# Expert loops of ScalarE and VectorE: hinted back edge, and the usual branch laid out first

**Profiler page.** The page is one execution under the profiler, slowest core; times in us unless marked ns, Lnnn a source line. Parts: engine busy times, 40 slices in busy tenths (PEclk is TensorE's granted clock), DMA queues, the critical chain, the costliest instruction groups (busy, mean ns, idle before and its releaser), DMA issues.

```text
span 1792.0 us, 21601 instructions
## 1 busy us (share of the span) xinstructions
PE 1676.0 (94%) x7944; PEld 1366.2 (76%) x7945; DVE 1308.4 (73%) x1211; ACT 964.9 (54%) x940; POOL 93.2 (5%) x102
## 2 busy tenths in 40 slices
PE   4999997999979999889999989899998989999996
PEld 3877886788868778777878868787787877878884
DVE  7997676777678556667878878687886868855445
ACT  2344564434333445646757767677676776744332
POOL 1015020000000311100000000000000000000000
PEclk9999998999989999979999999999999999999998
DMA  8995436787329434366978979698796978955500
GB/s 333 361 334 197 157 121 251 307 310 279 118 95 381 148 141 141 117 282 229 363 277 336 343 266 368 257 346 333 287 368 254 357 282 328 373 190 188 188 24 25
DMA packets 64761, 450.51 MB, mean 251 GB/s; under 512 B 9107, under 2 KB 9107, under 8 KB 10517
## 3 DMA queue, kind: packets, MB, share of 16 engines
q1 hardware_dynamic: 63956, 449.27, 66.4%
q0 software_dynamic: 704, 0.05, 0.0%
HBM read 448.24 MB, written 1.05 MB: 251 GB/s over the span
## 4 chain that ended last, share of the span: by engine, by line
PE 88%; DVE 6%; issue 4%; ACT 1%; DMA 1%; DVEq 0%; SPq 0%; POOL 0%; ACTq 0%; POOLq 0%
PE ps L767 25%; PE ps L768 24%; PE ps L769 24%; PE ps L1106 2%; PE ps L870 2%; PE ps L1113 1%; PE ps L924 1%; DVE w_lo L1188 1%; PE ps L926 1%; PE ps L927 1%; PE ps L810 1%; PE ps L958 1%; DMA X<-in_x_dram 1%; PE ps L949 1%; DVE nat L1203 1%
## 5 line engine op out<-in xcount | busy, mean ns | idle before, releaser
L1188 DVE TENSOR_TENSOR w_lo<-raw_a,w_hi 128x2048 fp32r<-128x2048 f32 x189 | 434.3, 2304 | 205.3 <-ACT w_hi L511 153.9
L1188 DVE TENSOR_TENSOR w_lo<-raw_b,w_hi 128x2048 fp32r<-128x2048 f32 x186 | 425.5, 2291 | 92.8 <-ACT w_hi L511 92.3
L511 ACT ACTIVATE w_hi<-raw_a 128x2048 fp32r<-128x2048 f32 x189 | 360.4, 1911 | 148.0 <-DMA raw_a<-in_stream_dram 75.0
L511 ACT ACTIVATE w_hi<-raw_b 128x2048 fp32r<-128x2048 f32 x186 | 355.7, 1912 | 66.6 <-PE ps L769 66.6
L767 PE MATMUL ps<-w_hi,xt_hi 128*128 128x512 f32 (+1 forms) x864 | 341.9, 396 | 1.2 <-DVE xt_lo L1226 1.2
L769 PE MATMUL ps<-w_hi,xt_lo 128*128 128x512 f32 (+1 forms) x864 | 334.2, 387 | 0.0
L768 PE MATMUL ps<-w_lo,xt_hi 128*128 128x512 f32 (+1 forms) x864 | 333.5, 386 | 0.0
L767 PE MATMUL ps<-w_hi,xg_hi 128*128 128x512 f32 x616 | 258.2, 419 | 29.2 <-DVE w_lo L1188 27.6
L768 PE MATMUL ps<-w_lo,xg_hi 128*128 128x512 f32 x616 | 248.3, 403 | 0.0
L769 PE MATMUL ps<-w_hi,xg_lo 128*128 128x512 f32 x616 | 248.2, 403 | 0.0
L767 PE MATMUL ps<-w_hi,aT_hi 128*128 128x512 f32 x484 | 192.7, 398 | 2.7 <-DVE aT_lo L1311 1.5
(11 more groups left out here) (231 smaller groups left out, 1707.8 us busy)
## 6 DMA issues: line engine op xcount, KB each, us to landing
raw_b<-in_experts_dram SPq DMA_DIRECT2D x168, 1024.0 KB, 4.8
raw_a<-in_stream_dram SPq DMA_DIRECT2D x128, 1024.0 KB, 5.6
raw_a<-in_experts_dram SPq DMA_DIRECT2D x98, 1024.0 KB, 4.9
raw_b<-in_stream_dram SPq DMA_DIRECT2D x29, 1024.0 KB, 5.1
table<-in_mix_table_dram SPq DMA_DIRECT2D x2, 576.0 KB, 6.6
X<-in_x_dram SPq DMA_DIRECT2D x1, 1024.0 KB, 10.9
G<-in_post_mix_dram SPq DMA_DIRECT2D x2, 512.0 KB, 6.8
G<-in_post_ffn_dram SPq DMA_DIRECT2D x2, 512.0 KB, 7.5
```

The source lines that it names most:

```text
L511: act.activation(w_hi[:, at % SPLIT_SLOTS, :], raw(j), ACT.Copy).then_inc(hi_done, 1)
L1188: dve.tensor_tensor(w_lo[:, a, :], raw(j), w_hi[:, a, :].bitcast(F32), ALU.subtract).then_inc(lo_done, 1)
```

**Starting point.**

| what | value |
|---|---|
| time, median of 3 runs | 1796.85 us (1795.57 to 1799.93) |
| span of the profiled execution | 1792.0 us |
| PE busy | 1676.0 us, 94% |
| DVE busy | 1308.4 us, 73% |
| ACT busy | 964.9 us, 54% |
| DMA | 450.51 MB, mean 251 GB/s |
| chain that ended last | PE 88%, DVE 6%, issue 4%, ACT 1%, DMA 1% |

**Computes.**

```python
def moe_swiglu(h, w_router, b_router, w_exp_gate, w_exp_up, w_exp_down):
    logits = (h @ w_router).astype(jnp.float32) + b_router.astype(jnp.float32)
    top_vals, top_idx = lax.top_k(logits, TOP_K)
    top_w = jax.nn.softmax(top_vals, axis=-1)
    combine = jnp.sum(jax.nn.one_hot(top_idx, N_EXPERTS, dtype=jnp.float32) * top_w[..., None], axis=-2)
    out = jnp.zeros_like(h)
    for e in range(N_EXPERTS):
        y = swiglu(h, w_exp_gate[e], w_exp_up[e], w_exp_down[e])
        out = out + combine[..., e:e + 1].astype(h.dtype) * y
    return out
```

**Change tried.** The loops of ScalarE and VectorE over the experts get a hint for their closing branch: each turn begins with an instruction that names that branch as likely taken. In both loops the test `count > P` becomes `count < P + 1`, with the two bodies exchanged, so the body for at most 128 tokens lies right behind the test and the other one behind it. The first body now ends with a jump over the second, where before it was the second that ran on into the loop's end. The loops of TensorE and the DMA queue are not changed.

```diff
--- before.py
+++ after.py
@@ -726,7 +726,7 @@
             act.wait_ge(routed, 1)
             gathered_high(0)
 
-            with act.Fori(0, EXPERTS) as e:
+            with nc.Fori(0, EXPERTS, engines=[act.engine], hint_back_edge=True) as e:
                 m0 = act.snap(e * PASS + M_STATIC)
                 group0 = act.snap(e * GF + GF)
                 uses = act.snap(e * (16 * (PASS // FFN_SLOTS)))
@@ -743,14 +743,14 @@
                         if k == PASS - 2:
                             gathered_high(e * 2 + 2)
 
-                with act.If(count > P):
-                    expert(TILES)
-                with act.Else():
+                with act.If(count < P + 1):
                     expert(1)
 
                     act.wait_ge(pe_done, m0 + PASS)
                     act.wait_ge(sw_ready, e + 1)
                     act.activation(y_one, pair(2), ACT.Copy, scale=slot_w[:, 0:1]).then_inc(y_ready, 3)
+                with act.Else():
+                    expert(TILES)
 
             table_in(ACT.Sqrt, 4)
             roots(norm, [y_sum[:, t, :] for t in range(TILES)],
@@ -1567,7 +1567,7 @@
             expert_split(1, M_STATIC)
             gathered_low(0)
 
-            with dve.Fori(0, EXPERTS) as e:
+            with nc.Fori(0, EXPERTS, engines=[dve.engine], hint_back_edge=True) as e:
                 m0 = dve.snap(e * PASS + M_STATIC)
                 group0 = dve.snap(e * GF + GF)
                 e1 = dve.snap(e + 1)
@@ -1595,7 +1595,10 @@
                         if k == PASS - 2:
                             gathered_low(e * 2 + 2)
 
-                with dve.If(count > P):
+                with dve.If(count < P + 1):
+                    dve.sem_inc(allw_ready, 1)
+                    expert(1)
+                with dve.Else():
                     dve.wait_ge(y_ready, e * 3 + 3)
                     dve.tensor_copy(all_w[:, :], route[:, :, 2, bass.ds(e, 1)].rearrange("p t e -> p (t e)"))\
                        .then_inc(allw_ready, 1)
@@ -1606,9 +1609,6 @@
                         dve.scalar_tensor_tensor(y_sum[:, t, :], pair(2 + t), all_w[:, t:t + 1], y_sum[:, t, :],
                                                  ALU.mult, ALU.add).then_inc(y_ready, 1)
                     dve.memset(y_one, 0.0).then_inc(y_ready, 1)
-                with dve.Else():
-                    dve.sem_inc(allw_ready, 1)
-                    expert(1)
 
             for i in range(4):
                 t, half = divmod(i, 2)
```

**Outcome.** New time over old: 0.9775, so faster.

The kernel with the change takes 1755.68 us, median of 4 runs (1752.38 to 1756.87), where the kernel before took 1796.21 us (1793.62 to 1799.93) beside it. The ratio is 0.9775, with a 95% interval from 0.9758 to 0.9793: 40.5 us less.

A forecast was written before the change was run, and what follows sets the result against it. TensorE was taken to bound the experts, waiting at six edges for VectorE; removing 6 x (4.6 + 2.5) = 42 us, less 3 us, gave a likeliest time of 1758 us, range 1750 to 1792 us.

The forecast's parts named there:

- TensorE waits at six edges for VectorE, 4.59 us each, and loses about 2.5 us more to the clock: Between experts: TensorE waits 27.6 us in all for slab 2's low part, then runs 12 matmuls at 0.43 against 0.23 us.
- The sum of 42 us, less 3 us: Six edges at 4.6 + 2.5 us saved, less 3 us for edges going less well and the last expert.
- VectorE's sequencer is the cause, by fetches of instructions at its taken branches: VectorE at each edge: sequencer, not engine, stands still 2.71 us at the back edge and 6.03 us at the test's jump.
- the second stall is longer because a fetch was already under way: VectorE's jump from test to far body: 6.03 us against 2.71 us, as a fetch was already under way.
- The change removes the 6.03 us jump from the usual path by turning the test round, and the hint hides the 2.71 us: VectorE's loop: the 6.03 us jump leaves the usual path, and most of the 2.71 us at the back edge is hidden.
- the strongest way to the other side: New jump plus back edge cost as much as both old stalls, on ScalarE too: about 1815 us; chance of slower 0.08.
- The new jump at the turn's end costs about 3 us: Unhinted jump over the other body: if about 3 us, one fetch, VectorE is ready for slab 2 near 1141.3 us.
- ScalarE is ready at 1142.10 us, so TensorE need not wait: ScalarE's high part of slab 2 ends 1142.10 us; VectorE's low part done about 1144.5 us, before TensorE's idle at 1144.87 us.
- The last expert, which now takes the far jump, costs a little: Last expert's turn takes the far jump; its cost is within the 3 us taken off, shared with edges going less well.

**Why the prediction held in its time and missed in its mechanism.**

The gain comes from the hint on VectorE's loop, with which VectorE's code is no longer fetched at the edges. Before, VectorE's sequencer fetched instructions anew at each edge between two experts (5 packets of 8 KB) and stood still for 2.7 to 3.1 us at the loop's back edge and 5.6 to 6.2 us at the jump from the test into the far body, so TensorE waited 4.59 us an edge for the low part of slab 2 and then ran at a lower clock. With the hint alone on both engines, and the tests as they were, the kernel took 1753.94 us, against 1755.68 us with the whole change and 1794.66 us for the kernel before beside it. With both parts on VectorE alone it took 1755.10 us. With the hint on VectorE alone, the tests as they were, and ScalarE's loop without a hint and set to one of two places by hand, it took 1757.74 and 1757.12 us. The turned test alone took 1800.28 us, 5.6 us more than before.

- *TensorE waits at six edges for VectorE, 4.59 us each, and loses about 2.5 us more to the clock.* Right. The turns behind those edges became 6.4 us shorter each (109.24 to 102.92 us for the last of them). Worked out from the traces: 4.59 us of waiting, plus 5.37 us for 12 matmuls that take 2.79 us at 0.232 us each, less 0.46 us of a new wait and 0.27 us that the four products behind it took longer (1.99 against 1.72 us), is 6.4 us. The granted clock in the stretch just behind the old wait was 0.61 before, from the lower of TensorE's two levels (1.2 of 2.4 GHz) in most of that stretch. After, it is 1.00 from 1134.50 to 1141.00 us, where the same edge now lies.
- *The sum of 42 us, less 3 us.* Right in size: the six turns gave back 38.4 us. The prediction put 7.1 us on an edge where 6.4 us came, as it left out the new 0.46 us wait for VectorE's adds and the slower products behind it. Another 2.1 us came where none was expected: after the last expert, four products took 2.00 us after and 3.79 us before, with a granted clock of 0.88 after (1732 to 1746 us) and 0.68 before (1768 to 1784 us). These 2.1 us can't be put down to the change: from the last gather to the end the kernels that had no stall took between 27.5 and 31.1 us, so some of them as long as the kernel before (31.05 us). Like the 3.2 us ahead of the experts, they lie within what differs from one execution to the next.
- *VectorE's sequencer is the cause, by fetches of instructions at its taken branches.* Right, and borne out by the queue that carries instructions: 25 packets from 940 to 1565 us before, none with the hint. That the second stall is longer because a fetch was already under way is not quite what the queue shows: from 1139.00 to 1141.50 us, around the jump at 1140.88 us, it moves nothing, and then two packets fall in the 6.03 us, against one in the 2.71 us. The Trainium skill, page "Runtime: NRT & Kernel Launch", section "Instruction fetch mechanics", says that a taken branch to code outside the window held by an engine forces a fetch before it can go on; the 2.71 and 6.03 us with their packets agree. The same section calls the prefetch purely sequential; no run here shows in what order code is fetched ahead, with the hint or without.
- *The change removes the 6.03 us jump from the usual path by turning the test round, and the hint hides the 2.71 us.* This step failed. The turned test on its own does not remove the long stall: it takes it from the test (now 0.03 us) and puts it on the back edge (6.68 us behind 2.70 us at the jump over the other body). The two together are 9.38 us, against 8.74 us before, so on VectorE this is what the prediction had named as the strongest way to the other side; ScalarE showed no stall there either. The hint on its own removes both stalls, the one at the jump into the other body included, and no instruction packets are left at the edge. The long stall belonged to the second far jump of an edge, wherever that was, not to the branch of the test. So the time was right for a reason other than the one given: the turned test, to which the prediction put the 6.03 us, gave nothing, and the hint gave that too. In this the hit was luck: it held because the change had both parts.
- *The new jump at the turn's end costs about 3 us.* Wrong for the whole change, where it costs nothing that shows: VectorE then waits 2.79 us for ScalarE's high part. Without the hint it was nearly right, 2.70 us.
- *ScalarE is ready at 1142.10 us, so TensorE need not wait.* Right: the low part of slab 2 now starts as ScalarE's high part ends.
- *The last expert, which now takes the far jump, costs a little.* It costs nothing with the hint: its turn is 192.68 us in both. With the turned test and no hint it was 198.06 us, 5.4 us more.

What stays open is why VectorE's loop fetched anew before, and with it how the hint ends that. ScalarE's loop of nearly the same length (about 247 instructions against 253) did not. With VectorE's loop placed by hand at slots 0, 64, 128 or 160 of a block of 256, and no hint, the kernel took 1757.55, 1756.55, 1756.78 and 1757.87 us, all without fetches at the edges. So the loop's length alone does not force them. Either the loop had an unlucky place that none of these slots meets, or entering it through the placing itself, which puts a taken branch ahead of the loop, is what matters; the runs don't tell these two apart, as the true slot before is not known. Nor do they tell whether the hint works as a hint or by the instruction that it adds, which moves the loop's code; a hint that names another branch, or an idle instruction in its place, would. Placing has a price at the entry: the first expert's turn took 105.7 to 107.7 us in these four (106.37 us at slot 64) against 103.9 us before. The same section of the Trainium skill's "Runtime: NRT & Kernel Launch" gives most engines an instruction memory of 32 KiB, 512 instructions, of which a loop of 253 would be an estimated half. The trace of the kernel before shows 5 packets an edge all the same.

**What to carry to other kernels.**

When an engine that feeds TensorE stands still at a loop's edge in "issue" next to its own branch, look at the queue that carries instructions in that stretch. Here it moved 5 packets at each edge, and a hint on the back edge, or another place for the loop, took away all of them and both stalls at once; both are worth a try. Exchanging the two bodies of a test so that the usual one comes first did not save a far jump here, it moved it to the end of the body; test it apart from the hint, as alone it cost 5.6 us. Price such a stall with the lower clock that follows it on TensorE: here 2.6 us came on top of 4.6 us.

**What the runs showed of the hardware.**

- Two far jumps of VectorE close together did not cost the same: 2.69 to 3.12 us for the first and 5.60 to 6.72 us for the second, in both orders of the code. At the six edges before, one instruction packet falls in the first stall and two in the second. That two fetches in a row make it longer is read from this and was not tested.
- A hint for one branch ended the stall of another one without a hint, and all instruction packets at the edges (25 to none in 625 us).
- The loop did without both hint and fetches at the edges at each of four places that were set by hand.
